# Three norms, the projections before them, the last feed-forward chunks and the router taken token tile by token tile

**Trace summary.** The page is one execution under the profiler, slowest core; times in us unless marked ns, Lnnn a source line. Parts: engine busy times, 40 slices in busy tenths (PEclk is TensorE's granted clock), DMA queues, the critical chain, the costliest instruction groups (busy, mean ns, idle before and its releaser), DMA issues.

```text
span 1395.3 us, 17342 instructions
## 1 busy us (share of the span) xinstructions
PE 1350.1 (97%) x6861; PEld 1125.2 (81%) x6861; DVE 1126.7 (81%) x1043; ACT 814.0 (58%) x821; POOL 244.5 (18%) x334
## 2 busy tenths in 40 slices
PE   5999999999999999989999999999999999999995
PEld 4887566999999986788888888888888888888884
DVE  2697867476776655568999999999999999999997
ACT  4532765233232314265777777777777777777772
POOL 3000681000000023002999100000000000000101
PEclk8999999999999999989999999999999999999998
DMA  9968446755445457448899999999999999999991
GB/s 318 356 226 298 155 145 232 278 182 178 162 147 182 147 186 241 167 145 324 298 406 385 372 411 347 398 391 360 413 376 369 411 349 398 393 354 410 368 413 58
DMA packets 122199, 409.76 MB, mean 294 GB/s; under 512 B 8337, under 2 KB 39234, under 8 KB 105218
## 3 DMA queue, kind: packets, MB, share of 16 engines
q1 hardware_dynamic: 114464, 382.24, 72.9%
q0 software_dynamic: 6576, 23.14, 5.3%
q10 hardware_dynamic: 1074, 3.23, 0.6%
HBM read 398.58 MB, written 9.99 MB: 293 GB/s over the span
## 4 chain that ended last, share of the span: by engine, by line
PE 89%; POOL 4%; DVE 3%; ACT 1%; SPq 1%; issue 1%; DMA 1%; POOLq 0%; ACTq 0%; DVEq 0%
PE ps L1877 27%; PE ps L1879 27%; PE ps L1878 27%; PE ps L2308 1%; POOL xn L746 1%; POOL o_rstd L744 1%; DMA raw<-in_w_qkv 1%; PE ps L2210 1%; SPq L520 1%; PE ps L1889 1%; DVE ring_lo L1674 1%; POOL o_msq L742 1%; PE ps L2152 1%; PE ps L2282 1%; PE ps L2231 0%
## 5 line engine op out<-in xcount | busy, mean ns | idle before, releaser
L1674 DVE TENSOR_TENSOR ring_lo<-raw,ring_hi 128x2048 fp32r<-128x2048 f32 (+1 forms) x210 | 450.4, 2167 | 35.2 <-ACT ring_hi L1102 35.1
L1102 ACT ACTIVATE ring_hi<-raw 128x2048 fp32r<-128x2048 f32 (+1 forms) x210 | 381.4, 1820 | 122.6 <-PE ps L1879 112.2
L1877 PE MATMUL ps<-ring_hi,xe 128*128 128x512 f32 x536 | 211.7, 395 | 2.0 <-DVE xe L1734 1.2
L1878 PE MATMUL ps<-ring_hi,xe 128*128 128x512 f32 x536 | 209.3, 390 | 0.0
L1879 PE MATMUL ps<-ring_lo,xe 128*128 128x512 f32 x536 | 209.3, 390 | 0.0
L845 ACT ACTIVATE ring_hi<-raw 128x2048 fp32r<-128x2048 f32 x52 | 99.1, 1912 | 152.8 <-PE ps L1879 141.0
L1246 DVE TENSOR_TENSOR ring_lo<-raw,ring_hi 128x2048 fp32r<-128x2048 f32 x52 | 118.1, 2287 | 74.7 <-ACT ring_hi L845 74.5
L1674 DVE TENSOR_TENSOR ring_lo_more<-raw,ring_hi_more 128x2048 fp32r<-128x2048 f32 (+1 forms) x70 | 151.6, 2166 | 12.6 <-ACT ring_hi_more L1102 12.6
L1102 ACT ACTIVATE ring_hi_more<-raw 128x2048 fp32r<-128x2048 f32 (+1 forms) x70 | 127.4, 1820 | 39.0 <-PE ps L1879 36.1
L1877 PEld LDWEIGHTS ps<-ring_hi,xe 128*128 128x128 f32 x536 | 101.1, 189 | 22.7 <-DVE xe L1734 1.6
L1879 PEld LDWEIGHTS ps<-ring_lo,xe 128*128 128x128 f32 x536 | 101.0, 188 | 21.2
(11 more groups left out here) (332 smaller groups left out, 2446.6 us busy)
## 6 DMA issues: line engine op xcount, KB each, us to landing
raw<-in_w_gu_e SPq DMA_DIRECT2D x128, 1024.0 KB, 8.9
raw<-in_w_down_e SPq DMA_DIRECT2D x88, 1024.0 KB, 9.3
raw<-in_w_gu_e SPq DMA_DIRECT2D x64, 768.0 KB, 7.1
raw<-in_ada_w SPq DMA_DIRECT2D x40, 1024.0 KB, 5.5
raw<-in_w_gu SPq DMA_DIRECT2D x44, 512.0 KB, 4.8
raw<-in_w_qkv SPq DMA_DIRECT2D x12, 1024.0 KB, 9.6
raw<-in_w_down SPq DMA_DIRECT2D x11, 1024.0 KB, 5.0
raw<-in_ada_w SPq DMA_DIRECT2D x16, 512.0 KB, 11.4
```

The costliest lines, as they stand in the source:

```text
L1102: act.activation(ehi[m % RINGM][:, 0:w], raw[:, (MOE_U0 + m) % RAW, 0:w], ACT.Copy).then_inc(hi_ready, 1)
L1674: dve.tensor_tensor(elo[m % RINGM][:, 0:w], raw[:, (MOE_U0 + m) % RAW, 0:w], ehi[m % RINGM][:, 0:w].bitcast(F32), ALU.subtract).then_inc(l ...
L1877: pe.matmul(out, l_hi, r_hi, start=first, stop=False)
L1878: pe.matmul(out, l_lo, r_hi, start=False, stop=False)
```

**Starting point.**

| | value |
|---|---|
| median of 3 runs | 1403.02 us |
| profiled execution | 1397.1 us, span 1395.3 us |
| TensorE busy | 1350.1 us (97% of the span) |
| VectorE busy | 1126.7 us (81%) |
| ScalarE busy | 814.0 us (58%) |
| GpSimd busy | 244.5 us (18%) |
| chain that ended last, share of TensorE | 89% |
| HBM read | 398.58 MB |
| mean granted clock of TensorE | 0.985 |

**Task.**

```python
# layer 0
h = modulate(rmsnorm(x, norm1_g_0), s1, sc1)
q, k, v = diff_project(h, w_qkv_0)                 # latent q, k get axial rotary
x = x + g1 * diff_out(diff_attend(q, k, v, lam0), subln_g_0, w_o_0, LAMBDA_INIT_0)
x = x + g2 * swiglu(modulate(rmsnorm(x, norm2_g_0), s2, sc2), w_gu_0, w_down_0)   # D_FF = 2816
# layer 1
x = x + g1 * fourier_mix(modulate(rmsnorm(x, norm1_g_1), s1, sc1), w_fourier_1)
x = x + g2 * moe_swiglu(modulate(rmsnorm(x, norm2_g_1), s2, sc2), w_router_1, w_gu_e_1, w_down_e_1)
y = rmsnorm(x, final_norm_g)

def fourier_mix(h, w_f):      # 2-D transform: tokens, and channels in 4 groups of 256
    f = jnp.fft.fft2(hg, axes=(1, 3), norm='ortho').real
    return f.reshape(b, l, d) @ w_f

def moe_swiglu(hf, w_router, w_gu_e, w_down_e):    # 8 experts, top 2
    gates = ...                                    # softmax, top_k, renormalised
    for e in range(N_EXPERTS):
        out = out + gates[:, e:e + 1] * swiglu(hf, w_gu_e[e], w_down_e[e])
```

**Patch.** ScalarE (`by_tiles`) and VectorE (`norm_scale`, `norm_tile`) norm one token tile at a time. Both projections take their second half of the columns tile by tile, over the whole inner dimension, and the transposes of a finished tile are put between the remaining tiles. The last two feed-forward chunks are accumulated together in PSUM, tile by tile, with one addition to `yacc` in place of two. The channel transforms of the Fourier mixing follow tile by tile, and units 1 to 4 and 6 of the eight modulation units of group 5 move to later places, units 2 to 5 behind the transforms of all tiles. The router's products are made tile by tile between the transposes. At the start of the kernel ScalarE makes the second weight block's high part after the last tile's modulation, and VectorE makes the low part in four pieces.

```diff
+            def by_tiles(n, turned, split):
+
+                high = (lambda k: high_part(n, split, k)) if split is not None else (lambda k: None)
+                square(n, 0)
+                scaled(n, 0)
+                square(n, 1)
+                modulate_tile(n, turned, 0)
+                scaled(n, 1)
+                high(0)
+                square(n, 2)
+                modulate_tile(n, turned, 1)
+                high(1)
+                modulate_tile(n, turned, 2)
+                high(2)
 
...
             first_modulate(0, 0)
             first_split_hi(1)
             first_square(2)
-            keep_turned(1)
-            first_modulate(0, 1)
-            split_hi(QKV0 + 1)
-            keep_turned(2)
-            first_modulate(0, 2)
+            for k in (1, 2):
+                keep_turned(k)
+                first_modulate(0, k)
             for q in range(1, MODS):
-                if q > 1:
-                    split_hi(QKV0 + q)
+                split_hi(QKV0 + q)
...
-            for s in range(WO0 + 2, FFN0 + 2):
+            for s in range(WO0 + 2, FFN0 + 1):
                 split_hi(s)
 
             act.wait_ge(ctx_stored, 32)
-            norm_rows(1)
-            modulate(1, 2, MODS + TURNS)
+            by_tiles(1, 2, MODS + TURNS)
+            split_hi(FFN0 + 1)
...
-            norm_rows(3)
-            modulate(3, 4, None)
-            for m in range(RING - 1):
-                hi(m)
+            by_tiles(3, 4, None)
+            hi(0)
...
+            hi(1)
...
+            def norm_tile(n, turned, k):
+                gs, vs = NORMS[n][0:2]
+                dve.wait_ge(xT_ps, 3 * (turned + TURNS) + k + 1)
+                for q in range(4):
+                    ins = dve.tensor_scalar(h32[:, q, k * P:(k + 1) * P],
+                                            ps[:, 2 * k, q * P:(q + 1) * P],
+                                            mod_a[:, n, q, COND[k]:COND[k] + 1],
+                                            modv[:, gs, vs, q, COND[k]:COND[k] + 1], ALU.mult, ALU.add)
+                ins.then_inc(h32_ready, 1)
...
             add_projection(0, 0, WO0)
             split_lo(FFN0)
+            dve.wait_ge(ctx_stored, 32)
+            add_projection(0, 1, WO0, (0, 1))
+            norm_scale(1)
+            norm_tile(1, 2, 0)
+            add_projection(0, 1, WO0, (2,))
+            norm_tile(1, 2, 1)
+            scale_last(1)
+            low = low_parts(MODS + TURNS)
+            low(0)
+            norm_tile(1, 2, 2)
+            low(1)
+            low(2)
             split_lo(FFN0 + 1)
-            add_projection(0, 1, WO0)
-
-            dve.wait_ge(ctx_stored, 32)
-            norm_dve(1, 2, MODS + TURNS)
...
-                    for n in range(6 if c else 0):
-                        if n == 3:
-                            low_hidden(c)
-                        add_y(c - 1, n)
+                    if 0 < c < FFC - 1:
+                        for n in range(6):
+                            if n == 3:
+                                low_hidden(c)
+                            add_y(c - 1, n)
+                    else:
+                        low_hidden(c)
...
-                add_y(FFC - 1, n)
-                dve.wait_ge(y_added, 6 * (FFC - 1) + n + 1)
+                add_y(FFC - 2, n)
+                dve.wait_ge(y_added, 6 * (FFC - 2) + n + 1)
                 add_gated(yacc, n)
-
-            norm_dve(2, 3, None)
+                if n == 3:
+                    norm_scale(2)
+                if n == 4:
+                    norm_tile(2, 3, 0)
+            norm_tile(2, 3, 1)
+            scale_last(2)
+            norm_tile(2, 3, 2)
...
-            add_projection(1, 1, WF0)
-            norm_dve(3, 4, None)
+            add_projection(1, 1, WF0, (0, 1))
+            norm_scale(3)
+            norm_tile(3, 4, 0)
+            add_projection(1, 1, WF0, (2,))
+            norm_tile(3, 4, 1)
+            scale_last(3)
+            norm_tile(3, 4, 2)
...
-            lo(0)
...
             select(0)
+            lo(0)
             numbers_of = ps[:, 6, 64:80].rearrange("p (e c) -> p e c", c=2)
             lo(1)
...
+            def turn_tile(n, k):
+                pe.wait_ge(xn_ready, 2 * n + k + 1) if k < 2 else pe.wait_ge(xn_last, n + 1)
+                for q in range(KC):
+                    ins = pe.transpose(ps[:, 2 * k + q // 4, (q % 4) * P:(q % 4 + 1) * P],
+                                       xn[:, k, q * P:(q + 1) * P], ident[:])
+                ins.then_inc(xT_ps, 1)
...
             def projection(first, w, hsem, hbase, after_tile):
-                for s in range(4):
-                    n, kh = s // 2, s % 2
-                    project(first, n, kh, s, 3 * n, proj_acc, 4 * w + 2 * n, hsem if s < 2 else None, hbase + TILES * kh,
-                            lambda k: after_tile(s, k))
+                for s in range(2):
+                    project(first, 0, s, s, 0, proj_acc, 4 * w, hsem, hbase + TILES * s, lambda k: after_tile(s, k))
+                for k in range(TILES):
+                    cols = slice(k * P, (k + 1) * P)
+                    for s in (2, 3):
+                        if k == 0:
+                            pe.wait_ge(lo_ready, first + s + 1)
+                        slot = (first + s) % RING
+                        for q in range(4):
+                            kc = 4 * (s - 2) + q
+                            ins = mm3(ps[:, 3 + k, :], h_hi[:, kc, cols], h_lo[:, kc, cols],
+                                      ring_hi[:, slot, q * HALF:(q + 1) * HALF], ring_lo[:, slot, q * HALF:(q + 1) * HALF],
+                                      kc == 0, kc == KC - 1)
+                        if k == TILES - 1:
+                            ins.then_inc(unit_used, 1)
+                    if k < 2:
+                        ins.then_inc(proj_acc, 1)
+                    after_tile(3, k)
 
...
+                if (s, k) == (3, 1):
+                    turn_tile(1, 0)
 
             projection(WO0, 0, hlo_ready, 3 * MODS, upper_heads)
-            turn_normed(1, lambda k: ada_unit(3, k) if k < 2 else None)
-            for k in range(2, KC - 2):
+            turn_tile(1, 1)
+            for k in range(3):
+                ada_unit(3, k)
+            turn_tile(1, 2)
+            for k in range(3, KC - 2):
                 ada_unit(3, k)
 
 
...
-            def fill(k):
-                for a in range((0, 1, 3)[k], (1, 3, 3)[k]):
-                    ada_unit(5, a)
-
-            turn_normed(2, fill)
-            for k in range(3, 5):
-                ada_unit(5, k)
+            def last_down(n, c):
+                k, half = n // 2, n % 2
+                cols = slice(k * P, (k + 1) * P)
+                slot = (FFN0 + NU + c - FFC) % RING
+                for j in range(2):
+                    w = slice(j * D + half * HALF, j * D + (half + 1) * HALF)
+                    ins = mm3(ps[:, 4 + n % 3, :], ff_hi[:, c % 2, j, cols], ff_lo[:, c % 2, j, cols],
+                              ring_hi[:, slot, w], ring_lo[:, slot, w], c == FFC - 2 and j == 0, c == FFC - 1 and j == 1)
+                return ins
+
+            pe.wait_ge(lo_ready, FFN0 + NU - 1)
+            pe.wait_ge(fflo_ready, 2 * FFC - 2)
+            for n in range(3):
+                pe.wait_ge(y_added, 6 * (FFC - 2) + n - 2)
+                last_down(n, FFC - 2)
+            pe.wait_ge(lo_ready, FFN0 + NU)
+            pe.wait_ge(fflo_ready, 2 * FFC)
+            for n in range(3):
+                last_down(n, FFC - 1).then_inc(y_ps, 1)
+            for n in range(3, 6):
+                pe.wait_ge(y_added, 6 * (FFC - 2) + n - 2)
+                a, b = last_down(n, FFC - 2), last_down(n, FFC - 1)
+                if n < 5:
+                    b.then_inc(y_ps, 1)
+                else:
+                    a.then_inc(unit_used, 1)
+                    b.then_inc(unit_used, 1)
+                if n == 4:
+                    turn_tile(2, 0)
+
+            turn_tile(2, 1)
+            ada_unit(5, 0)
             pe.wait_ge(late_loaded, 64)
             pe.wait_ge(dft_ready, 1)
             for k in range(TILES):
                 pe.wait_ge(h32_ready, 3 * (MODS + 1) + k + 1)
                 pe.wait_ge(h32_upper, 3 * (MODS + 1) + k + 1)
                 for g in range(4):
...
+                    if (k, g) == (1, 2):
+                        turn_tile(2, 2)
+                        ada_unit(5, 1)
...
-            for k in range(5, 7):
+            for k in range(2, 6):
                 ada_unit(5, k)
...
-            ada_unit(5, 7)
+            for k in range(6, KC):
+                ada_unit(5, k)
...
+                if (s, k) == (3, 1):
+                    turn_tile(3, 0)
 
             pe.wait_ge(ft_sum, 3)
             pe.wait_ge(ft_lo, 2)
             projection(WF0, 1, None, 0, between_tiles)
-            turn_normed(3)
-
             pe.wait_ge(route_loaded, 48)
-            for k in range(TILES):
+
+            def logits(k):
```

(71 more changed lines are left out.)

**Forecast.** The prediction took TensorE to set the time. Gains of 3 us at the start, 2 at the first norm, 3 behind the feed-forward and 3 at the router sum to 11 off 1403: 1392 us, 8 in 10 between 1386 and 1398.

**After the run.** The edit cost 0.69% of the run time.

The changed kernel is slower: 1410.24 us median of four runs (1407.70 to 1412.28) against 1401.9 us before; the ratio is 1.0069, 95% interval 1.0055 to 1.0083. The ratios in this document are the estimates on record; they differ by up to 0.16% from the quotients of the medians (here 1.0059). The profiled execution took 1407.7 us (span 1405.8 us).

The account below looks back on a forecast made before the run.

Parts of the forecast that it names:

- the term for the first norm: Around the first norm, 236 to 254 us: TensorE idles 2.35 us; norming tile 0 during the projection gains 2 us.
- as long as the weights keep up: Condition for gains ahead of the experts reaching the end whole; in the experts, transfers are busy at 0.99, TensorE never waits.
- contrary case: Later modulation units free the Fourier weights' buffers late: projection starts 10 us later, other gains fail, about 1407 us; slower: 0.03.
- The start, 3 us counted: Kernel start: ScalarE waits 4.89 us for a weight block, TensorE later 3.16 us; turning the order round gains 3 us.
- Behind the feed-forward, 3 us counted: At 516 to 537 us: TensorE idles 2.88 us, granted clock 0.92 takes about 1.7 more; 3 us gained.
- The router, 3 us counted: At 593 to 614 us: TensorE idles 3.91 us; waits for scaled rows mostly go, small VectorE steps stay; 3 us gained.
- the premise: TensorE sets the time, busy 640.00 of 640.00 us in the experts, so gains ahead of them arrive whole at the end.
- the two norms: The stretches around the first norm and behind the feed-forward, counted at 2 and 3 us gained.

**Why the prediction was wrong.**

The forecast was 1392 us, 11 us faster; the kernel became 10.5 us slower in the profiled executions, and in the timed ones it took 1410.24 us, a ratio of 1.0069.

**The main cause** is a load queue held up behind one block of weights. The change makes the high and the low part of the second feed-forward block behind the first norm, and not within the projection. The block's buffer is what the load of the sixth modulation unit waits for, and SyncE issues loads in one order, so that load and all behind it went out at 248.00 us and later, where the kernel before had issued the load by 229.7 us. TensorE stood 10.02 us for it. Two runs show that this is the cause. With only that late making put into the kernel before, TensorE's wait there is 12.0 us and the ratio to before is 1.0084. With only the order of the loads altered in the changed kernel, so that the block no longer stands ahead of those units, the wait is gone and the ratio falls from 1.0069 to 0.9996, with the parts made as late as ever. Moving away just the one product that waited did not measurably help (1.0056): TensorE stood 8.15 us one chunk later, for VectorE, which itself stood at blocks that were queued behind.

The Trainium skill ("Perfetto Trace Analysis", section "DMA Instruction — HWDGE (DVE, Sync)") puts the wait for a semaphore in the issuing sequencer, ahead of the making of descriptors, and says that on this chip the DMA engines themselves do not wait on semaphores. The trace agrees with the first: the load that was held starts at 248.00 us, 0.03 us after VectorE's low part ended, and the next loads are issued at 248.37 and 249.40 us, right behind it.

**The step that failed** is the term for the first norm: 2 us gained with tile 0 normed during the projection, and nothing charged for moving the second feed-forward block's parts. The condition "as long as the weights keep up" was checked in the experts, by the DMA share and the absence of waits there, and not here. At the first norm the weights did not keep up: the stretch became 9.16 us longer in place of 2 shorter. I counted what ScalarE, VectorE and TensorE would do. I did not follow the moved low part to the semaphore that releases a buffer, nor from the buffer to the load, nor from the load to the engine that needs it. For the Fourier weights I did follow that path, as a contrary case.

**The start, 3 us counted, no gain shown.** The wait of 3.16 us for the modulation row did go, and the second quarter's products came earlier, but then TensorE stood 3.24 us for the next modulation weights. Its timeline in the changed kernel:

```profile
35.51 1.08 PE L1937 MATMUL ps<-raw,cond 128*32 128x128 f32 x32
...
39.83 1.94 PE L1937 MATMUL ps<-raw,cond 128*32 128x128 f32 x32 [3.24 <-DMA raw<-in_ada_w]
```

The DMA share of 26 to 60 us was 1.06 before and 1.05 after, which fits a stretch that goes at the pace of the loads; no run isolates it. At a modulation product ahead of the attention, 118.48 us before and 118.50 after, both kernels are level. Single executions scatter here: the six profiles with the changed start reach that product between 117.25 and 121.06 us, the two with the old start at 118.48 and 118.56. The wait was there to be seen, and the DMA share beside it should have been read first.

**The first norm, 2 us counted.** The size was right for the engines' part: with the order of the loads altered, this stretch is 1.87 us shorter than before. In the changed kernel it is 9.16 us longer, and the feed-forward's first stretch another 1.45 us, since TensorE came back from the wait at a low clock: its first 48 products took 10.06 us in place of 8.59, and the granted clock of 236 to 255 us was 0.81 in the mean, so part of the stretch went at 1.2 in place of 2.4 GHz, after 10 us without work. The Trainium skill ("TensorE: Matmul & The Clock Gate", section "HAM oscillation — how this bites in real kernels") describes waits for DMA that throw the clock back to the lower level, so that the products behind each wait start cold; the trace agrees, 10.06 us against 8.59.

**Behind the feed-forward, 3 us counted.** The idle time at the norm did go: from 528 to 549 us, the stretch that matches the one read before, TensorE was busy 20.51 of 21.00 us at full clock. But up to the Fourier projection 0.25 us were lost, because the Fourier weights came late, as the prediction's strongest contrary case had it. The modulation units that free their buffers had moved behind the transforms. The Fourier loads, before and after, are

```profile
532.47 17.50 SPq L531 DMA_DIRECT2D raw<-in_w_fourier  x14
```

```profile
553.34 8.29 SPq L531 DMA_DIRECT2D raw<-in_w_fourier  x14
```

ScalarE could only make the first high part at 561.42 us, and TensorE stood 3.6 us in the token transforms. In the three kernels with those units moved forward the stretch from the modulation fold in the feed-forward to the Fourier projection takes 72.75 to 72.80 us, where it took 77.42 before, 4.62 us shorter with the loads reordered too; the ratio falls from 0.9996 to 0.9948 when the other hold is gone too. With the loads reordered alone it takes 80.40 us: TensorE waits 4.6 us, and the granted clock of 537 to 560 us is 0.91. The contrary case was right in its mechanism and wrong in its rank: it is the second cause. Its sum was also off, since 1403 us with no gain and a start 10 us later make 1413 and not 1407; that 1407 lies near the measured 1410.24 is luck, as most of the loss came from another place. The 28.69 us that it read in the queue belong to three modulation loads ahead of the Fourier weights, and not to the Fourier weights themselves.

**The router, 3 us counted.** From within the Fourier projection to the router's row selection 1.81 us were gained in the changed kernel, and 2.81 us with the loads reordered and the Fourier buffers freed early. The term arrived in part in the first and nearly whole in the second.

**What is gained or lost ahead of the experts arrives whole.** From the router's row selection to the end the kernel before takes 782.3 us, the changed one 782.2, and the one with the loads reordered and the Fourier buffers freed early 782.4. This part of the premise held, for the loss as for a gain.

The terms without the start came out about right in sum: with both holds of the queue gone the kernel takes 0.9948 of the time before, some 7 us less, where the two norms and the router were counted at 8. In part this is luck, since the stretch behind the feed-forward gained 4.62 us and was counted at 3. What failed is that reordering work on the engines also reorders when buffers come free.

**What to carry to other kernels.**

Before moving an instruction that is the last reader of a shared buffer, list what waits for that buffer: the next load in it, all loads behind that one in the same queue, and the engine that needs them first. The row of the load queue in the timeline shows the hold beforehand: a long row, which merges several loads with their waits, says where a load stands, and the order of the stream says behind whose buffer. If the reader has to come late, move its load to a later place in the queue; here that alone was worth 0.7%. At the start, where the DMA share was 1.05, taking a wait of 3.16 us off TensorE brought one of 3.24 us for a load. The share alone does not decide it: around the first norm it was 1.04 before, and 1.87 us were still gained there once the loads were reordered.

**What was not expected.**

A stall that is taken away at one place can come back nearly whole at the next: 10.02 us at a modulation unit became 8.15 us at the second feed-forward chunk when only the waiting product was moved, with the queue held 43.33 and 43.31 us. The queue's row, still as long as before the move, shows why.
